# A convolution branch laid out by (channel, phase) rows, and its shuffles made through a DRAM scratch

## The edit

Rows of the convolution tiles become (channel, phase) in place of (phase, channel): row 4 * channel + phase. The product `dt_` is stored to a DRAM scratch `dz` in one transfer, and each of the four `Z` tiles is read from it in one, after the store has landed. The normed values go to a scratch `yz` in four transfers and come back in one, after the four have landed. That makes 5 + 5 transfers a chunk in place of 16 + 16. VectorE may write `dt_` again once the store has landed, and waits no more for the `Z` tiles. The weight build, the block of ones for the sums and the per-row constants follow the new order of rows; the constants come in a second load (`fm1`). With PH = 4: US = 512, E = 1, NDU = 9, so the shapes and the number of matmuls stay as they were.

```diff
+PH = 4
+CG = 128 // PH
+US = S // PH
+E = 512 // US
+NDU = (30 + PH - 1) // PH + 1
+WC = NDU * PH
...
+    dz_d = nc.dram_tensor("dz", [8, 128 * PH, US], F32, kind="Internal").ap()
+    yz_d = nc.dram_tensor("yz", [8, 128 * PH, US], F32, kind="Internal").ap()
...
 (TensorE, conv)
-                T.wait_ge(w_done, gg + 1)
-                T.wait_ge(z_in[c % 2][g], 64 * (c // 2 + 1))
+                T.wait_ge(w_done, E * (gg + 1))
+                T.wait_ge(z_in[c % 2][g], 16 * (c // 2 + 1))
...
 (VectorE, glu)
                 if c:
-                    for g in range(4):
-                        V.wait_ge(z_in[(c - 1) % 2][g], 64 * ((c - 1) // 2 + 1))
+                    V.wait_ge(dz_out, 16 * c)
...
 (VectorE, build_w)
-                V.tensor_tensor(out=Wd[gg % 3][:].rearrange("p (a c) -> p a c", c=32).bitcast(F32R),
-                                in0=id32[:].unsqueeze(1).broadcast_to([128, 36, 32]),
-                                in1=wt[:, gg * 36:gg * 36 + 36].unsqueeze(2).broadcast_to([128, 36, 32]),
-                                op=MUL).then_inc(w_done, 1)
+                for e in range(E):
+                    g0 = (E * gg + e) * WC
+                    V.tensor_tensor(out=Wd[gg % 3][:, e, :].rearrange("p (d c r) -> p d c r", c=CG, r=PH).bitcast(F32R),
+                                    in0=chm[:].unsqueeze(1).unsqueeze(3).broadcast_to([128, NDU, CG, PH]),
+                                    in1=wt[:, g0:g0 + WC].rearrange("p (d r) -> p d r", r=PH).unsqueeze(2)
+                                    .broadcast_to([128, NDU, CG, PH]), op=MUL).then_inc(w_done, 1)
...
 (VectorE, ln_c)
-                for g in range(4):
-                    V.wait_ge(yp_in[c % 2][g], 64 * (c // 2 + 1))
+                V.wait_ge(yp_in[c % 2], 16 * (c // 2 + 1))
...
 (SyncE)
+                Q.dma_start(out=dz_d[c].rearrange("(p j) u -> p j u", j=PH), in_=dt_[:]).then_inc(dz_out, 16)
+                Q.wait_ge(dz_out, 16 * (c + 1))
                 for g in range(4):
                     if c >= 2:
                         b, f, d = FL["cv", 4 * (c - 2) + g]
                         Q.wait_ge(full[b], f)
-                    for j in range(4):
-                        Q.dma_start(out=Zt[c % 2][g][32 * j:32 * j + 32, 0:512],
-                                    in_=dt_[32 * g:32 * g + 32, j, :]).then_inc(z_in[c % 2][g], 16)
+                    Q.dma_start(out=Zt[c % 2][g][:, :, 0:US],
+                                in_=dz_d[c, 32 * PH * g:32 * PH * (g + 1), :].rearrange("(e p) u -> p e u", p=128)
+                                ).then_inc(z_in[c % 2][g], 16)
             for c in range(8):
+                for g in range(4):
+                    Q.wait_ge(lnb_done, 4 * c + g + 1)
+                    Q.dma_start(out=yz_d[c, 32 * PH * g:32 * PH * (g + 1), :].rearrange("(e p) u -> p e u", p=128),
+                                in_=Rc[:, 4 * c + g, :].rearrange("p (e u) -> p e u", e=E)).then_inc(yz_out, 16)
                 if c >= 2:
                     Q.wait_ge(lnc_done, c - 1)
-                for g in range(4):
-                    Q.wait_ge(lnb_done, 4 * c + g + 1)
-                    for r in range(4):
-                        Q.dma_start(out=yp[c % 2][32 * g:32 * g + 32, r, :],
-                                    in_=Rc[32 * r:32 * r + 32, 4 * c + g, :]).then_inc(yp_in[c % 2][g], 16)
+                Q.wait_ge(yz_out, 64 * (c + 1))
+                Q.dma_start(out=yp[c % 2][:], in_=yz_d[c].rearrange("(p r) u -> p r u", r=PH)).then_inc(yp_in[c % 2], 16)
```

More of the change, by code:

```diff
@@ L233, in build @@
     gb_d = din("gb", [4, 128, 2048])
-    fm_d = din("fm", [128, 192])
-    cst_d = din("cst", [128, 416])
-    wt_d = din("wt", [128, 32 * 36])
+    fm_d = din("fm", [128, 72])
+    fm1_d = din("fm1", [128, 24 + 96 * E])
+    cst_d = din("cst", [128, 384 + CG])
+    wt_d = din("wt", [128, 32 * E * WC])
+    dz_d = nc.dram_tensor("dz", [8, 128 * PH, US], F32, kind="Internal").ap()
+    yz_d = nc.dram_tensor("yz", [8, 128 * PH, US], F32, kind="Internal").ap()
     FL = plan_fills()
@@ L258, in build @@
         identb = const("identb", 128, BF16, 2)
-        fm = const("fm_s", 192, F32, 4)
+        fm = const("fm_s", 216, F32, 4)
         stat = const("stat", 128, F32, 4)
@@ L264, in build @@
         AB = R1o + 65536
-        assert AB + 80192 <= 229344, AB
+        assert AB + 80096 <= 229344, AB
         R0 = nc.alloc_sbuf_tensor_at("R0", [128, 16, 2048], BF16, offset=R0o)
@@ L277, in place, with cfm @@
             uid["n"] += 1
-            assert off + n <= 80192, (name, off + n)
+            assert off + n <= 80096, (name, off + n)
             return nc.alloc_sbuf_tensor_at("%s_%d" % (name, uid["n"]), shape, dt, offset=AB + off)
         psc = fm[:, 0:8]
-        invc = fm[:, 128:192]
+        invc = fm[:, 8:72]
         def swv(c, kk):
-            return fm[:, 8 + c * 3 + kk: 9 + c * 3 + kk]
+            return fm[:, c * 3 + kk: c * 3 + kk + 1]
+        def cfm(k, g):
+            return fm[:, 24 + 32 * E * k + g: 25 + 32 * E * k + g]
         def y0(c, lo, hi):
@@ L317, in build @@
         bones = place("bones", [128, 128], F32, 79200)
-        id32 = place("id32", [128, 32], F32, 79712)
+        chm = place("chm", [128, CG], F32, 79712)
         U = [[place("U", [128, 528], F32, 2112 * (2 * c + j)) for j in range(2)] for c in range(4)]
@@ L322, in build @@
         tf = place("tf", [128, 16], F32, 27264)
-        gpost = place("gpost", [128, 2048], F32, 65600)
+        gpost = place("gpost", [128, 2048], F32, 65792)
         wo0h = [place("wo0", [128, 8, 512], BF16, o) for o in (28736, 57408)]
@@ L328, in build @@
         xn1 = [place("xn", [128, 2048], BF16, 16384 + 4096 * j) for j in range(2)]
[L329 to L344, removed]
+        tmp0 = [place("tmp", [128, 512], F32, 73984 + 2048 * j) for j in range(2)]
+        w1ct = [place("w1c", [128, 16, 256], BF16, o) for o in (45312, 57600)]
+        sig = [place("sig", [128, 512], F32, 53504 + 2048 * j) for j in range(2)]
+        dt_ = place("dt", [128, PH, US], F32, 26880)
+        Zt = [[place("Z", [128, E, US + NDU - 1], F32, 2080 * (4 * j + g)) for g in range(4)] for j in range(2)]
+        wt = place("wt", [128, 32 * E * WC], F32, 35072)
+        Wd = [place("Wd", [128, E, NDU * 128], F32, o) for o in (16640, 21760, 65792)]
+        sqs = [place("sq", [128, 512], F32, 70912 + 2048 * j) for j in range(2)]
+        acs = place("acs", [128, 512], F32, 75008)
+        acq = place("acq", [128, 512], F32, 77056)
+        wg1 = [place("wg1", [128, 16, 128], BF16, o) for o in (45312, 49408, 53504)]
+        gs = [place("gs", [128, 2048], F32, o) for o in (28736, 57600, 65792)]
+        yp = [place("yp", [128, PH, US], F32, o) for o in (16384, 36928)]
+        mean = place("mean", [128, US], F32, 24576)
+        rstd = place("rstd", [128, US], F32, 24576 + 4 * US)
         w1st = [place("w1s", [128, 16, 512], BF16, o) for o in (0, 16416)]
@@ L368, in build @@
         wu_in = sems("wu_in", 4)
-        bones_in, id32_in = sem("bones_in"), sem("id32_in")
+        bones_in, chm_in, fm1_in = sem("bones_in"), sem("chm_in"), sem("fm1_in")
+        dz_out, yz_out = sem("dz_out"), sem("yz_out")
         gpost_in, gpre1_in, gp1_in = sem("gpost_in"), sem("gpre1_in"), sem("gp1_in")
@@ L376, in build @@
         wg1_ch = sems("wgate1_in", 3)
-        yp_in = [sems("yp%d_in" % j, 4) for j in range(2)]
+        yp_in = sems("yp_in", 2)
         w1s_in = sems("w1s_in", 2)
@@ L634, in conv @@
                     T.wait_ge(zero_set, 1)
-                T.wait_ge(w_done, gg + 1)
-                T.wait_ge(z_in[c % 2][g], 64 * (c // 2 + 1))
+                T.wait_ge(w_done, E * (gg + 1))
+                T.wait_ge(z_in[c % 2][g], 16 * (c // 2 + 1))
                 b, f, d = FL["cv", gg]
                 T.wait_ge(drained[b], d - 1)
-                for du in range(9):
-                    ins = T.matmul(banks[b], lhsT=w[:, du * 128:(du + 1) * 128].bitcast(F32R),
-                                   rhs=z[:, du:du + 512].bitcast(F32R), start=(du == 0), stop=(du == 8))
+                for e in range(E):
+                    for du in range(NDU):
+                        ins = T.matmul(banks[b][:, e * US:(e + 1) * US],
+                                       lhsT=w[:, e, du * 128:(du + 1) * 128].bitcast(F32R),
+                                       rhs=z[:, e, du:du + US].bitcast(F32R), start=(du == 0), stop=(du == NDU - 1))
                 ins.then_inc(full[b], 1)
@@ L660, in tensor_program @@
                         T.wait_ge(drained[b], d - 1)
-                        T.matmul(banks[b], lhsT=bones[:], rhs=acs[:], start=True, stop=True).then_inc(full[b], 1)
+                        for e in range(E):
+                            ins = T.matmul(banks[b][:, 0:US], lhsT=bones[:], rhs=acs[:, e * US:(e + 1) * US],
+                                           start=(e == 0), stop=(e == E - 1))
+                        ins.then_inc(full[b], 1)
                         T.wait_ge(acq_done, 32)
```

(98 more changed lines are left out.)

## The computation

```python
def odd_mixer(h, w_in, sconv_w, dconv_w, dconv_b, cnorm_g, cnorm_b, w_out):
    p = h @ w_in
    hc, bc, cc, ga, gb, g = jnp.split(p, ...)
    c_out = bc * causal_depthwise_conv(cc * hc, sconv_w)           # 3 taps
    d = ga * jax.nn.sigmoid(gb)
    d = causal_depthwise_conv(d, dconv_w) + dconv_b                # 31 taps
    d = jax.nn.silu(layer_norm(d, cnorm_g, cnorm_b))               # over the 1024 channels
    y = jnp.concatenate([c_out, d], axis=-1) * jax.nn.silu(g)
    return y @ w_out
```

## Where the time went without the edit

| | before |
|---|---|
| profiled execution, span of the slowest core (core 4) | 2171.4 us |
| spans of the 8 cores | 2164.6 to 2171.4 us |
| mean granted TensorE clock, by core | 0.998 to 0.999 |
| TensorE matmul busy | 2114.1 us (97%) |
| VectorE, ScalarE, GpSimd busy | 971.4, 624.1, 609.4 us |
| chain that ended last | PE 92%, DMA 4% |
| TensorE busy in 1150 to 1200 us (convolution stage) | 49.70 of 50.00 us |
| TensorE busy in 1250 to 1300 us (convolution stage) | 49.77 of 50.00 us |
| TensorE busy in 1350 to 1400 us (convolution stage) | 49.71 of 50.00 us |
| TensorE busy in 1400 to 1450 us (gate stage) | 49.10 of 50.00 us |
| TensorE busy in 1450 to 1500 us (gate stage) | 49.74 of 50.00 us |
| DMA share in 1250 to 1300 and in 1450 to 1500 us | 0.21, 0.40 |

### Its profile

One profiled execution on the slowest core, in us unless ns is written; L12 is line 12 of the kernel. 1 busy time (PEld: TensorE's weight loads), 2 busy tenths in 40 slices (PEclk: granted clock), 3 DMA queues, 4 the chain that ended last, 5 costly groups with the idle time before them and its releaser, 6 DMA issues.

```text
span 2171.4 us, 35256 instructions; the slowest of 8 cores (2164.6 to 2171.4 us)
## 1 busy us (share of the span) xinstructions
PE 2114.1 (97%) x12232; PEld 1098.1 (51%) x12460; DVE 971.4 (45%) x1158; ACT 624.1 (29%) x1234; POOL 609.4 (28%) x651
## 2 busy tenths in 40 slices
PE   5999999999999999999999999999999999999998
PEld 3544566666666444444445555544444444444443
DVE  5500177777777687444433232266422222222222
ACT  4511255555554311233322222333000000012221
POOL 0000166666666401233323333400000000003333
PEclk9999999999999999999999999999999999999999
DMA  9442066667676528766661313263422222463444
GB/s 269 124 68 30 16 87 91 94 96 93 87 97 97 86 46 126 175 194 194 194 147 39 78 39 78 54 132 83 81 39 39 39 40 39 78 117 139 152 151 160
DMA packets 203982, 216.61 MB, mean 100 GB/s; under 512 B 162337, under 2 KB 173089, under 8 KB 190241
## 3 DMA queue, kind: packets, MB, share of 16 engines
q1 hardware_dynamic: 180674, 142.52, 27.2%
q0 software_dynamic: 23136, 71.83, 21.2%
HBM read 198.04 MB, written 33.55 MB: 107 GB/s over the span
## 4 chain that ended last, share of the span: by engine, by line
PE 92%; DMA 4%; issue 1%; POOL 1%; DVE 1%; ACT 1%; SPq 0%; POOLq 0%; DVEq 0%; ACTq 0%
PE ps L430 58%; PE ps L694 10%; PE ps L621 9%; PE ps L509 5%; PE ps L640 3%; PE ps L554 2%; PE ps L523 2%; DMA ATt<-At 2%; PE ps L532 1%; PE ps L581 1%; DMA wg<-w0g 1%; PE ps L442 1%; DMA xq<-x 1%; DMA R<-xn 0%; SPq L1452 0%
## 5 line engine op out<-in xcount | busy, mean ns | idle before, releaser
L430 PE MATMUL ps<-R,w1s 128*128 128x512 bf16 x2008 | 440.1, 379 | 2.1
L1271 POOL TENSOR_TENSOR At<-Cr 128x512 bf16<-128x512 f32 (+3 forms) x320 | 289.3, 914 | 272.4 <-DVE Cr L972 234.5
L430 PE MATMUL ps<-R,wg 128*128 128x512 bf16 x1500 | 333.4, 379 | 2.0 <-issue 0.2
L430 PEld LDWEIGHTS ps<-R,w1s 128*128 128x128 bf16 x2048 | 200.4, 98 | 241.6
L430 PE MATMUL ps<-R,wh 128*128 128x512 bf16 x1005 | 250.4, 379 | 1.2
L430 PEld LDWEIGHTS ps<-R,wg 128*128 128x128 bf16 x1536 | 149.5, 98 | 176.3 <-issue 2.1
L430 PE MATMUL ps<-R,w1c 128*128 128x512 bf16 x1000 | 221.8, 379 | 3.3 <-DMA R<-xn 1.9
L972 DVE TENSOR_TENSOR_SCAN Cr<-ps,Cr,msk 128x512 f32<-128x512 f32 (+2 forms) x192 | 207.9, 1083 | 31.5 <-ACT ps L769 10.3
L769 ACT ACTIVATE ps<-ps 128x512 f32<-128x512 f32 (+3 forms) x320 | 164.9, 520 | 152.8 <-PE ps L523 120.7
L972 DVE TENSOR_TENSOR_SCAN Cr<-ps,msk 128x512 f32<-128x512 f32 (+3 forms) x128 | 143.1, 1119 | 107.6 <-ACT ps L769 88.4
L621 PE MATMUL ps<-R,R 128*128 128x512 bf16 x753 | 167.7, 379 | 0.8
(11 more groups left out here) (132 smaller groups left out, 1985.7 us busy)
## 6 DMA issues: line engine op xcount, KB each, us to landing
xr<-x SPq DMA_DIRECT2D x16, 1024.0 KB, 8.0
x1s<-xr SPq DMA_DIRECT2D x16, 1024.0 KB, 5.1
w1s<-w1s POOLq DMA_DIRECT2D x8, 2048.0 KB, 14.8
xr<-x1s SPq DMA_DIRECT2D x16, 1024.0 KB, 7.2
out<-xr SPq DMA_DIRECT2D x15, 1024.0 KB, 4.8
wh<-w0h POOLq DMA_DIRECT2D x32, 384.0 KB, 6.1
xt<-x SPq DMA_DIRECT2D x8, 1024.0 KB, 15.3
xq<-x SPq DMA_DIRECT2D x8, 1024.0 KB, 17.6
```

The source lines that it names most:

```text
L430: ins = T.matmul(banks[b], lhsT=w[:, dc, c0:c0 + 128], rhs=src[:, dc, tg * 512:(tg + 1) * 512], start=(dc == 0), stop=(dc == 15))
L1271: G.tensor_tensor(out=At[t % 5][:, 0:n], in0=C[:, 512 * c:512 * c + n], in1=C[:, 512 * c + 1:512 * c + 1 + n], op=SUB).then_inc(sub_done, 1)
```

## Expected

The prediction took TensorE to bound both changed stages. From 2173.8 us it added 0 to 2 us for the first chunk and subtracted nothing, giving 2174.5 us, between 2168 and 2181.

## On the chip

New time over old: 1.0017, so close to no change.

| | before | after |
|---|---|---|
| median | 2174.21 us | 2177.14 us |
| ratio to before, 95% interval | | 1.0017 [1.001, 1.0025] |
| profiled execution, span of the slowest core | 2171.4 us | 2174.3 us |
| first projection of the chunks to the first convolution, mean of 8 cores | 41.6 us | 44.9 us |
| first convolution to the end, each of the 8 cores | 1032.9 to 1033.0 us | 1032.9 to 1033.0 us |

The kernel is slower by 0.17%, 3.7 us (2.2 to 5.4). The medians are over all 20 runs of each kernel, in some of which one die ran at a lower clock (up to 2603 us), and the ratio is over the runs without that, so the two medians lie only 2.9 us apart. Two rows of the table place it: from the first convolution to the end nothing has changed, and the stretch ahead of it is 3.3 us longer.

A forecast was written before the change was run, and what follows sets the result against it.

The forecast's parts named there:

- TensorE bounds both stages, so there is nothing to gain: Both changed stages: TensorE is busy 49.7 of every 50 us, its work stays, so removing 12.1 us of issuing gains nothing.
- Later chunks have room: Store and read of the product in later chunks: about 9.5 us, under the 16.1 us from first issue to first convolution.
- The danger named: Contention in every chunk: a round trip of 19 us makes TensorE wait 3 us in each of 7 chunks, for 2195 us.
- The first chunk, the term that was mis-sized: First chunk's store and read beside a 1 MB weight load: 11 to 14 us against 11.9; TensorE loses 0 to 2 us, once.
- The gate stage: Path from norm to product: about 12 us against 13.1 before; a few microseconds here would not reach TensorE.

## Looking back

### Why the prediction was right, and which step of it missed

**The outcome and its main cause.** Forecast was 2174.5 us, within 2168 to 2181, and no change over 2%; measured were 2177.14 us in the median of all runs, and 1.0017 [1.001, 1.0025] of the time before. The forecast had TensorE lose 0 to 2 us, once. The main cause of the measured loss is that one place: in the first chunk the 1 MB store of the product runs beside a 1 MB weight load, lands after 9.9 to 11.8 us, by core, in place of the 4.0 us of the median store, and TensorE waits 0.4 to 2.4 us for the first `Z` tile on every core. With the weight load alone held back until the store had landed, TensorE waited on no core for `Z`, and the kernel took 1.0001 [0.999, 1.0011] of the time before; with `Z` filled straight from the product again it took 0.9999 [0.9988, 1.0009]. That this is the cause is shown; its size is less sure. The waits of 0.4 to 2.4 us are less than the 3.7 us (2.2 to 5.4) of the measured loss, and what makes up the rest was not isolated: longer waits for the transposes ahead, and the lower clock that followed some of the waits, are both in the traces.

**TensorE bounds both stages, so there is nothing to gain: right.** SyncE's 12.1 us of issuing in every chunk became 2.1 (0.3 for the store, 1.7 for the four reads), and the product tile came free earlier. From the first convolution to the end each core took 1032.9 to 1033.0 us in the profiles of before and after. In a second profile of the change two cores took 1034.5 us, with a granted clock of 0.50 right after the wait for the first `Z` tile.

**Later chunks have room: right.** The round trip was put at 9.5 us against 16.1. In a later chunk the store landed in 4.5 us and the first `Z` tile in 4.4 us, 8.9 us in all. That this comes so near is in part luck: the store had been put at 6.3 us and the read at 3, one too high and the other too low by about as much. What was not seen is why the room is larger there: two convolutions of the chunk before end inside it, and GpSimd's sums hold the weight load back until 7.9 us after the store. The danger named, a round trip of 19 us in every chunk for 2195 us, did not come. (Its 19 us were said to rest on a store of 15 us; with the 3 us of the read that makes 18, not 19.)

**The first chunk, the term that was mis-sized.** The path was put at 11 to 14 us against 11.9, a loss of 0 to 2 us. Where the slowest core was followed it took 14.6 us (11.8 for the store, 2.7 for the read), and the waits went up to 2.4 us, 2.6 in a second sample. So the term was small by half a microsecond at its upper end, and its size was not the 0.7 us that the total assumed but 1.5 us in the mean of the cores. Nor did it count that a wait can be followed by a lower clock: on 4 of the 24 cores that waited for this tile, in three profiles, the granted clock was then 0.50 for some 3 us, and the convolution took 3.37 to 3.88 us where it otherwise took 2.3. As the time is that of the slowest core, the upper end counts more than the mean.

**The gate stage, wrong in size, right in effect.** The new path was put at 12 us, as long as before. It took 18.4 us against 13.1: four stores of 256 KB that go out within 2.4 us landed in 6.7 us in the median and not in 3, beside the chunk before's 1 MB read and a weight load of 512 KB, and the read has to wait for the last. ScalarE's waits for a gate tile rose from 1.0 to 18.8 us on the slowest core. That TensorE would not be reached held: it was busy for 50.00 of 50 us there on that core, and with this path put back alone the kernel took 1.0021 [1.001, 1.0032] of before, no less than with it.

**Not foreseen.** In the profiles TensorE also waits longer for the last transposes ahead of the first convolution: 1.45 and 1.2 us in two samples with the change, 0.3 and 0.6 us in two without. The two variants that ran at the time of before had 1.06 and 1.6 us of it, so its share in the measured time is not settled; with waits of that size the time of before was reached all the same.

**Two transfers at once.** The first store and the weight load, of 1 MB each and issued 0.9 us apart, landed in 11.8 and 11.6 us, while the store took 4.5 us with the weight load held back. The Trainium skill, "DMA: Bandwidth & Descriptors", section "Rules for kernel authors", says that transfers issued from different engines all run on the same 16 DMA engines and interleave, so that spreading them brings no bandwidth; the trace agrees. The same section of the Trainium skill has a transfer that reads what another wrote wait for the first one's completion semaphore. The change does so, and this wait is what makes the first read depend on the last byte of the store.

### What to carry to other kernels

A detour through DRAM makes the first consumer wait for the last byte of the store, where many small copies let it start after its own few; so look at the tightest chunk, most often the first, where no older work fills the time and a prefetch is issued at the same moment. A prefetch that is needed much later (here 38 us after its issue) can be moved behind the store with one wait. Cutting the number of transfers gained nothing here, as their issuing did not delay TensorE, which bounds the stage. And a wait of 2 us on TensorE may cost more than 2 us: look at the granted clock right behind it.

### What the runs showed of the hardware

- The same first store of 1 MB landed in 3.8 to 4.6 us, by core, with the weight load held back and in 9.9 to 11.8 us beside that 1 MB load from the GpSimd queue; the load took 11.6 us then, and 8.5 us in the median. Held back until the store had landed, it ran beside the four reads of 256 KB instead, and took 11.3 us.
- Four stores of 256 KB, sent within 2.4 us, landed in 6.7 us in the median, beside a 1 MB read and a 512 KB weight load; a read of 256 KB, the first of four, landed in 2.5 us in the first chunk and in 4.4 us in a later one.
- Copies of 64 KB, 2.1 us to landing in the median, took 6.5 to 8.6 us, by core, when they were the first ones beside the 1 MB weight load.
- After waits of 2.1 to 2.4 us for `Z`, TensorE's granted clock fell to 0.50 for some 3 us on 4 of 24 cores and stayed at 1.00 on others that had waited as long (2.31 us on core 3 of the first profile); the nine matmuls behind the wait then took 3.37 to 3.88 in place of 2.3 us.
